# DeltaNet mixer: substitution groups of 3, 4 and 3 scan steps instead of 4, 4 and 2

### Which function is being tuned?

```python
def delta_scan(q, k, v, beta, g, s0):
    ...
    k_beta = k * beta[..., None]
    m = jnp.where(strict, jnp.einsum('bhnid,bhnjd->bhnij', k_beta, k) * decay, 0.0)
    rhs = jnp.concatenate([v * beta[..., None], k_beta * jnp.exp(cum)[..., None]], axis=-1)
    sol = lax.linalg.triangular_solve(m + jnp.eye(CHUNK, dtype=m.dtype), rhs, left_side=True, lower=True,
                                      unit_diagonal=True)
    ...
    def step(s, inp):
        qd, ke, uu, ww, aa, dc = inp
        v_new = uu - jnp.einsum('bhcd,bhdv->bhcv', ww, s)
        o = jnp.einsum('bhcd,bhdv->bhcv', qd, s) + jnp.einsum('bhcs,bhsv->bhcv', aa, v_new)
        s = s * dc[..., None, None] + jnp.einsum('bhcd,bhcv->bhdv', ke, v_new)
        return s, o
```

### Which lines change?

The groups become steps 0 to 2, 3 to 6 and 7 to 9 (`DN_STEPS`). Substitution stays three passes over 128 partitions. `collect(0)` moves up behind the stores of unit 5 and becomes two transfers of 48 rows; as these leave 32 partitions unwritten, POOL sets `dn_block_u` to zero at the start of the stage. POOL's share of the elementwise work ends with unit 8 (`HEAD` = 9). The blocks of units 14 and 15 are no longer stored on their own; 24 gathers instead of 16 bring the third group. Stage dn_a loads step 0's blocks only; step 1's are loaded at the start of the scan. In the scan SP waits for the second group at step 3 and for the third at step 7.

```diff
-DN_GROUP = 8
+DN_STEPS = (0, 3, 7, 10)
...
-    HEAD = DN_GROUP + 3
+    FIRST, SECOND = 2 * DN_STEPS[1], 2 * DN_STEPS[2]
+    HEAD = FIRST + 3
...
+    def group(st):
+
+        return sum(st >= x for x in DN_STEPS[1:])
...
-        return d * 64 + st % 4 * 16
+        return d * 64 + (st - DN_STEPS[group(st)]) * 16
...
         for b in range(DN_RING):
-            sp.wait_ge(ma_st[b], stored(b, (g + 1) * DN_GROUP))
-        sp.dma_start(bu[:, :, :].rearrange("q r c -> q (r c)"), A["dn_u"][g]).then_inc(g_in, 16)
+            sp.wait_ge(ma_st[b], stored(b, 2 * DN_STEPS[g + 1]))
+        rows = 16 * (DN_STEPS[g + 1] - DN_STEPS[g])
+        for d in range(2):
+            q = slice(64 * d, 64 * d + rows)
+            sp.dma_start(bu[q, :, :].rearrange("q r c -> q (r c)"), A["dn_u"][g, q, :]).then_inc(g_in, 16)
...
-            for n in range(DN_GROUP):
+            for n in range(FIRST):
                 blocks(n)
                 store(n)
-            store(DN_GROUP)
+            sp.wait_ge(s.emptied, 1)
             collect(sp, 0)
-            blocks(DN_GROUP)
-            for n in range(DN_GROUP + 1, HEAD):
+            for n in range(FIRST, HEAD):
                 blocks(n)
                 store(n)
             for n in range(HEAD, N):
-                if n < 2 * DN_GROUP:
+                if n < SECOND:
                     blocks(n)
                 store(n)
...
             sp.wait_ge(s.d_st, 16)
-            for st in range(2):
-                for d in range(2):
-                    load_blocks(sp, st, d)
+            for d in range(2):
+                load_blocks(sp, 0, d)
...
+            nc.gpsimd.memset(bu[:, :, :], 0.0).then_inc(s.emptied, 1)
             clear(nc.gpsimd, pc).then_inc(s.cleared, 1)
...
             for b in range(DN_RING):
                 sp.wait_ge(ma_st[b], stored(b, N))
+            for d in range(2):
+                load_blocks(sp, 1, d)
             for st in range(2, T):
                 if st == 3:
                     sp.wait_ge(s.taken, 1)
-                    for n in range(2 * DN_GROUP, N):
+                    for n in range(SECOND, N):
                         gather(sp, n)
-                if st in (4, 8):
-                    g = st // 4
+                if st in DN_STEPS:
+                    g = group(st)
                     sp.wait_ge(s.sub, g)
                     put_blocks(sp, g, s.d_st)
                     sp.wait_ge(s.d_st, 16 * g)
```

More of the change, by code:

```diff
@@ L1335, in gathered @@
     def gathered(g):
-        return 16 * (g + 1) if g < 2 else 32 + 64 * (N - 2 * DN_GROUP)
+        return 32 * (g + 1) if g < 2 else 64 + 64 * (N - SECOND)
     def stored(b, n):
-        return sum(80 if m < 2 * DN_GROUP else 16 for m in range(b, n, DN_RING))
+        return sum(80 if m < SECOND else 16 for m in range(b, n, DN_RING))
     def store_blocks(sp, n, tile, sem):
         _, st, d, _ = U[n]
-        at = st // 4 * P * 1024 + blocks_at(st, d) * 1024
+        at = group(st) * P * 1024 + blocks_at(st, d) * 1024
         for b in range(4):
@@ L1405, in deltanet @@
     plan = Plan(nc, mark)
-    with Stage(nc, "dn_a", "r_in*5 e0 e kb kb_v kbt kbc kbc_a em em_v kk qk mt at og og_out zeroed cleared taken sub d_st chain pchain") as s:
+    with Stage(nc, "dn_a", "r_in*5 e0 e kb kb_v kbt kbc kbc_a em em_v kk qk mt at og og_out zeroed emptied cleared taken sub d_st chain pchain") as s:
         R = [plan.take(f"dn_rel{i}", [P, HEADS, P]) for i in range(5)]
```

### What does the profiler show before the change?

How to read it: one execution, slowest core, us unless ns; L and a number is a source line. 1 busy time by engine, 2 the same in 40 slices (tenths; PEclk the granted TensorE clock), 3 DMA queues, 4 the chain that set the end, 5 groups by cost and what they waited for, 6 DMA issues and landing times. The chain is left out here.

```text
span 2064.4 us, 20224 instructions
## 1 busy us (share of the span) xinstructions
PE 1741.2 (84%) x7678; PEld 1202.8 (58%) x7678; DVE 1133.2 (55%) x1316; ACT 834.8 (40%) x1099; POOL 344.2 (17%) x448
## 2 busy tenths in 40 slices
PE   6898979975897839969899889970999999999981
PEld 3453745465455638944336654540788888888860
DVE  3621942178124536644423231337888888888874
ACT  4112124311224626632100001331677777777752
POOL 0000310031000678200122241220010101010100
PEclk9899989988898969979889999985999999999996
DMA  9720200020000833320332024113899999999965
GB/s 368 242 93 2 82 0 1 0 82 0 0 1 27 238 104 106 99 73 0 86 103 82 0 82 167 67 58 138 331 380 402 383 402 382 399 386 401 385 221 183
DMA packets 105705, 338.24 MB, mean 164 GB/s; under 512 B 35050, under 2 KB 44829, under 8 KB 80905
## 3 DMA queue, kind: packets, MB, share of 16 engines
q1 hardware_dynamic: 97024, 314.28, 40.2%
q0 software_dynamic: 4608, 16.78, 3.2%
q10 hardware_dynamic: 3977, 5.90, 1.1%
HBM read 303.83 MB, written 33.09 MB: 163 GB/s over the span
## 5 line engine op out<-in xcount | busy, mean ns | idle before, releaser
L2805 DVE TENSOR_TENSOR w_lo<-w_raw,w_hi 128x2048 fp32r<-128x2048 f32 x192 | 438.3, 2291 | 65.4 <-ACT w_hi L2751 65.4
L2751 ACT ACTIVATE w_hi<-w_raw 128x2048 fp32r<-128x2048 f32 x192 | 367.7, 1917 | 136.5 <-PE ps L2707 134.4
L489 PE MATMUL ps<-hT,w_mixer 128*128 128x512 f32 (+1 forms) x768 | 311.1, 565 | 5.6 <-PEq L186 4.7
L489 PEld LDWEIGHTS ps<-hT,w_mixer 128*128 128x128 f32 x768 | 146.8, 193 | 161.3 <-issue 158.0
L2705 PE MATMUL ps<-w_hi,xsT_hi 128*128 128x512 f32 x512 | 202.9, 396 | 2.4 <-DVE xsT_lo L2810 2.4
L2707 PE MATMUL ps<-w_hi,xsT_lo 128*128 128x512 f32 x512 | 200.3, 391 | 0.0
L2706 PE MATMUL ps<-w_lo,xsT_hi 128*128 128x512 f32 x512 | 200.2, 391 | 0.0
L2526 PE MATMUL ps<-w_out,yT 128*128 128x512 f32 x256 | 114.7, 603 | 3.5 <-DMA router<-in_moe_router 3.5
L2680 POOL DMA_INDIRECT moe_sum<-y,idx_col x16 | 31.6, 1978 | 490.7 <-ACT y L2771 459.8
L2705 PEld LDWEIGHTS ps<-w_hi,xsT_hi 128*128 128x128 f32 x512 | 96.8, 189 | 22.0 <-DVE xsT_lo L2810 2.8
L2707 PEld LDWEIGHTS ps<-w_hi,xsT_lo 128*128 128x128 f32 x512 | 96.5, 189 | 20.4
(11 more groups left out here) (463 smaller groups left out, 2818.0 us busy)
## 6 DMA issues: line engine op xcount, KB each, us to landing
w_raw<-in_moe_w_gate SPq DMA_DIRECT2D x64, 1024.0 KB, 6.8
w_raw<-in_moe_w_up SPq DMA_DIRECT2D x64, 1024.0 KB, 8.6
w_raw<-in_moe_w_down SPq DMA_DIRECT2D x64, 1024.0 KB, 8.9
w_mod_row<-in_w_mod SPq DMA_DIRECT2D x32, 512.0 KB, 5.2
w_mod<-in_w_mod SPq DMA_DIRECT2D x8, 1024.0 KB, 14.6
w_mixer<-in_w_in SPq DMA_DIRECT2D x4, 2048.0 KB, 10.1
dn_ma<-dn_ma SPq DMA_DIRECT2D x16, 512.0 KB, 3.3
dn_mT<-dn_ma SPq DMA_DIRECT2D x20, 256.0 KB, 3.7
```

The source lines that it names most:

```text
L489: last = nc.tensor.matmul(S.ps[:, 3 * (i % 2) + c, 0:n], S.w[:, k, b["col"]:b["col"] + P], S.hT[:, k, t0:t0 + n], start=(k == 0), stop=(k ...
L2751: nc.scalar.activation(wh[q % RING][:, :], S.raw[q % RAW][:, :], ACT.Copy).then_inc(s.hi, 1)
L2805: nc.vector.tensor_tensor(wl[q % RING][:, :], S.raw[q % RAW][:, :], wh[q % RING][:, :].bitcast(F32), ALU.subtract).then_inc(s.lo, 1)
```

### How long did it take before?

| | |
|---|---|
| median of 3 runs | 2067.55 us (2067.2 to 2069.07) |
| the profiled execution's own time | 2066.28 us |
| its span, first to last instruction | 2064.4 us |
| mean granted TensorE clock | 0.91 of full speed |
| busy: TensorE, VectorE, ScalarE, POOL | 1741.2, 1133.2, 834.8, 344.2 us |

### What happened to the run time?

New time over old: 1.0032, so close to no change.

The changed kernel takes 2075.18 us (median of 14 runs, 2072.42 to 2077.71) against 2068.58 us for the kernel before (14 runs, 2063.2 to 2072.93): a ratio of 1.0032, with a 95% interval of 1.0023 to 1.0040. It is **slower by 6.6 us, 0.3%**. The forecast was 2073.8 us, by its terms +6.4 us.

The account below looks back on a forecast made before the run. POOL's substitution was taken to bound dn_a's end, and POOL's pass plus write, issue and landing to leave the scan nothing to spare. -9.8 + 13.4 + 2.8 = +6.4 us over the 2067.55 us median gave 2073.8 us, range 2070.3 to 2078.0.

Parts of the forecast that it names:

- dn_a's end hangs on POOL; the earlier collect moves it: In dn_a, POOL's substitution sets the end; the earlier collect starts POOL 6.7 us earlier (5.1 to 7.9).
- POOL's pass grows: In dn_a, one or two more VectorE pushes fall in POOL's first pass: +0.6 us (0 to 1.3).
- Eight block loads, 3.7 us: Eight block loads leave dn_a, 3.7 us earlier; issued first in the scan, they stay hidden there.
- Front sum: The scan opens 6.7 - 0.6 + 3.7 = 9.8 us earlier (7.5 to 11.6).
- The wait at step 3: In the scan, step 3's p5 cannot start before t = 51.8, so TensorE stands for 14.0 us.
- The cost of the due step: In the scan, the second group due one step earlier delays step 4's p5 by 13.4 us (12.5 to 16).
- The clock: In the scan, TensorE's granted clock drops again after the wait: +2.8 us (1.5 to 3.3; 0 if it holds).
- The third group: In the scan, POOL ends it at t = 85.5, before step 7 at t = 105.2: no cost.
- The sum: Whole kernel: -9.8 + 13.4 + 2.8 = +6.4 us, slower.
- A: Rival: step 3's wait is there but nearly paid for, +2.8 us or 2070.4 us; chance 0.13 (within 4.1 us).
- B: Rival: faster, as POOL's second pass no longer takes 41 us; 2057.8 us if no wait is left; chance 0.04.
- C: Rival: no front gain in dn_a beyond the 3.7 us of block loads; +12.5 us, or 2080; chance 0.04.

Follow-up runs that it names:

- 4, 4, 2 kernel: The changed kernel with groups of 4, 4 and 2 steps again, everything else of the change kept: 2066.32 us, 0.9993 of the kernel before.
- 2, 4, 4: The changed kernel with groups of 2, 4 and 4 steps, gathers still written down at step 3: 2096.50 us, 1.0146 of the kernel before.
- half a pass: The changed kernel with POOL's second substitution stopped after 15 of its 31 pairs: 2061.37 us, 0.9974 of the kernel before.

### Why was the prediction right, point by point?

- *dn_a's end hangs on POOL; the earlier collect moves it.* Right. The copies began 6.24 us earlier (forecast 6.7). Issue to first copy was 4.09 us, where I had put 0.35 + 3.7 from the row of dn_mT; the rows' upper end, 5.1, was that of a queue with a store ahead. The Trainium skill's fit (DMA: Bandwidth & Descriptors, section on the anatomy of one DMA), which is for another issuing path, gives an estimate of 2.45 us after the second issue, so 2.8; the trace does not agree with it. Unit 5's store itself was issued 0.84 us later than before, counted from the stage's start.
- *POOL's pass grows.* Right in kind, too small: the term was +0.6 us, bounded by 1.3, and it measured 45.28 against 43.71, **+1.57**. VectorE instructions with both inputs in SBUF (the decay mask and the scaling of k) that fall in the pass: 13 before, 14 in the 4, 4, 2 kernel (43.83 us), 18 in the changed one, 22 with 2, 4, 4 (46.44 us). That is near 0.3 us each, and the pass without any, in the scan, takes 40.1. I had counted units and forgot that each brings two such instructions. The cover behind the pass shrank with the earlier end: the second collect was issued at 738.87 and the write at 745.14, 6.3 us apart instead of 11, which still sufficed.
- *Eight block loads, 3.7 us.* Right: 3.78 less between the pass' end and the scan, and 3.77 back when the loads were put back. They cost nothing in the scan.
- *Front sum.* 8.45 us instead of 9.8, within its bounds. The step from step 0 to step 1 took 13.95 us instead of 13.27, but as step 3 waits for POOL this is swallowed by the wait. Over all eleven executions profiled here it is 12.95 to 14.23 us, whichever groups the kernel has.
- *The wait at step 3.* Right: idle time before p5 12.43 us (forecast 14.0, from which the longer first step and the quicker dn_mT take 1.5), start at t = 50.96 (forecast 51.8). The prediction's remark that POOL's pass is as long as four steps holds only with the 10.41 us of write, issue and landing behind it: 41.38 + 10.41 against 51.2. dn_mT landed 3.3 us behind its issue instead of 4.1. The cost of the due step was 50.96 + 13.34 - 51.79 = 12.5 us, at the lower bound of my 12.5 to 16, for 13.4.
- *The clock.* Right in kind and measured by itself: 2.05 us for a term of 2.8.
- *The third group.* Right: POOL ended at t = 85.40, step 7 (t = 106.4) came 13.34 us after step 6.
- *The sum.* Counted to the last p5: -8.45 + 12.51 + 2.05 - 0.04 (step 8's own wait of before) = +6.07 us. Forecast +6.4. The gain was over-estimated by 1.35 us and the loss by 1.7, and the two errors cancel; the closeness of the total is partly luck.
- *The rivals.* A, nearly paid for, lies outside the measured interval. B, a shorter second pass, is what half a pass brings about: of the kernels with groups of 3, 4 and 3 it is the only one below the kernel before, and in the changed kernel the pass kept its 41.38 us. C is refuted by the front gain of 8.45 us; with groups of 2, 4 and 4 something like it does appear, in the landing of the write.

### What carries over to other kernels?

When a helper engine works one group ahead of a loop, write down for every group when it is ready and when it is due, on the loop's own clock. Here the second group was ready exactly when step 4 needed it, so moving it to step 3 put a whole step's length on the path, and a shorter first group could give back only what its collect had waited. And before moving a wait in a queue, list what stands behind it: in the first kernel with groups of 2, 4 and 4 the gathers behind the wait of step 2 cost another 12.5 us at the last p5. And an earlier end of the helper pays only as long as what follows it keeps pace: there 6.6 us of earlier end opened the scan 1.9 us earlier.

### What did the runs show of the hardware?

POOL's long elementwise pass is longer by about 0.3 us for each 128x256 or 128x512 VectorE instruction with two SBUF inputs beside it (13, 18 and 22 of them: 43.71, 45.28 and 46.44 us; of the others counted, 44.02 us for 13, 44.89 to 45.25 for 17 and 46.01 for 21), while VectorE's work beside it in the scan, mostly with one input in PSUM, leaves the second group's at 41.31 to 41.48 us, clearing included, in all ten executions that run it whole. Set against the same instructions of the second pass, the extra time lies on those POOL instructions that overlap such a VectorE instruction: 4.5 us on 23 of them before and 6.0 us on 26 in the changed kernel, and less than nothing (-0.4 and -0.3 us) on the rest. The Trainium skill (GPSIMD Engine Reference, key points) names the same cause, SBUF interfaces that GpSimd shares with VectorE when the latter reads two SBUF inputs; the trace agrees.

Stage dn_a began at 663.41 to 667.06 us in executions of kernels that are alike up to it. So two single spans can't be compared to better than that, and counting from the stage's start takes this part away. Whether it is scatter of executions or differs from kernel to kernel, one trace each can't tell.
